# Two more projections by Strassen's scheme, with the result additions in PSUM

### What does this kernel compute?

```python
mod = (silu(cond) @ w_ada + b_ada)
h = rmsnorm(x, g_norm1) * (1.0 + sc1) + sh1
(qa, ka, va, qb, kb, vb, zb, ab, bb, qc, kc, vc, ga, gb, gc) = split_cols(h @ w_in)   # q, k, v, z: 512 columns each; g: 1024
oa = diff_attention(rope(qa), rope(ka), va, ...)      # branch a
ob = bidir_gated_delta(qb, kb, vb, ...)               # branch b, a recurrence over chunks of tokens
oc = neighborhood_attention(qc, kc, vc, ...)          # branch c (latents), dense attention (context)
merged = sigmoid(ga) * (oa @ w_br_a) + sigmoid(gb) * (ob @ w_br_b) + sigmoid(gc) * (oc @ w_br_c)
x = x + gt1 * (merged @ w_out)
x = x + gt2 * expert_choice_ffn(h2, ...)              # 16 experts
```

### What was edited?

`qc` and `kc` leave the plain fill and become the first of six Strassen chunks, so that there are twelve pairs a layer for eight. The result additions that TensorE can make by going on with the sum in a PSUM bank are made there (a product without `start`); three remain on GpSimd, in a pair that had seven. The sums of weight blocks go into the ring in place of a tile of their own. `qc` is written in the order of its grid by several pieces. The first group of the recurrence gets 27 credits where it had 45, two of the hooks take two rotations each, and what does not fit the gaps runs behind the last one.

```diff
-FAST = [("ga", 0), ("ga", 1), ("gb", 0), ("gb", 1)]
-FILL = [("ada", 4), ("ada", 5), ("va", 0), ("ada", 6), ("qc", 0), ("ada", 7), ("fold", 7), ("vc", 0), ("ada", 8), ("qa", 0),
-        ("ada", 9), ("ka", 0), ("ada", 10), ("kc", 0), ("ada", 11), ("fold", 11)] + FAST
+FAST = [("kc", 0), ("qc", 0), ("ga", 0), ("ga", 1), ("gb", 0), ("gb", 1)]
+FILL = [("ada", 4), ("ada", 5), ("va", 0), ("ada", 6), ("ada", 7), ("fold", 7), ("vc", 0), ("ada", 8), ("qa", 0),
+        ("ada", 9), ("ada", 10), ("ka", 0), ("ada", 11), ("fold", 11)] + FAST
...
-STEPS = (8, 7, 7, 7, 8, 8)
+FIRST_STEPS, STEPS = (4, 4, 4, 4, 5, 6), (8, 7, 7, 7, 8, 8)
...
-GAPS |= {(_i, _j): _q for _i in range(5) for _j, _q in enumerate(STEPS)}
+GAPS |= {(_i, _j): _q for _i in range(5) for _j, _q in enumerate(STEPS if _i else FIRST_STEPS)}
...
-        n = min(4, 4 * len(ready) - at)
+        n = min(8 if hook in ((0, 5), (1, 1)) else 4, 4 * len(ready) - at)
...
         if (name, i) == PLAIN[-1] and j == 4:
-            out += [(kind, 0) for kind in ("t3", "t2", "s1", "s2", "t1", "s3", "t4")]
+            out += [(kind, 0) for kind in ("t3", "t2", "s1")]
         if kind_of(name) == "fast":
             g, r = 2 * FAST.index((name, i)) + j // 7, j % 7
+            if (g, r) == (0, 0):
+                out += [("s2", 0), ("t1", 0)]
             if r == 1:
-                out += [("s4", g)]
+                out += [("s3", g), ("s4", g)] + ([("t4", 0)] if g == 0 else [])
             if r == 2:
-                out += [("u2", g), ("c11", g)]
+                out += [("c11", g)]
             if r == 3 and g + 1 < NPAIRS:
-                out += [("s1", g + 1), ("s2", g + 1), ("s3", g + 1)]
+                out += [("s1", g + 1), ("s2", g + 1)]
             if r == 4:
-                out += [("u3", g)]
+                out += [("c22", g)]
             if r == 5:
-                out += [("c12a", g), ("c12", g), ("c22", g)]
-            if r == 6:
-                out += [("c21", g)]
+                out += [("c12", g)]
...
+        def quarter_of(out, a, right, name):
+            row = out[:, 2 * TH * a:2 * TH * a + 2 * TH]
+            if name != "qc":
+                return [(row[:, TH * right:TH * right + TH], lambda x: x[:, 0:TH])]
+            v = row[:, 0:TS].rearrange("p (q r c) -> p r q c", q=NTS, r=GROWS)
+            rows = [(0, TH // GRID_W), (TH // GRID_W, GROWS)][right]
+            n = GRID_W * (rows[1] - rows[0])
+            pieces = [(v[:, rows[0]:rows[1]], lambda x: x[:, 0:n].rearrange("p (r q c) -> p r q c", q=NTS, c=COLS))]
+            return pieces + ([(row[:, TS:], lambda x: x[:, n:TH])] if right else [])
...
                         elif kind == "s2":
                             if g:
                                 pool.wait_ge(sig["unit_computed"], fast_unit(l, g - 1, 2) + 1)
                             else:
-                                pool.wait_ge(sig["rotated_stored"], 16 * len(ROTATED) * (l + 1))
-                            add(S2, S1, A11, ALU.subtract, kind)
+                                pool.wait_ge(sig["rotated_stored"], 16 * (len(ROTATED) * l + 5))
+                            add(S2, A21, A11, ALU.subtract, kind)
...
                     for r, (x, y, need) in enumerate((
-                            (A11, B11, None), (A12, B21, None), (S2, T2, "s2"), (S1, B12, "s1"), (A21, T3, "s3"), (A12, B22, "s4"),
+                            (A11, B11, None), (A12, B21, None), (S2, T2, "s2"), (A21, B12, "s1"), (A11, T3, "s3"), (A12, B22, "s4"),
                             (A22, T4, "t4"))):
...
-                            last = mm(bank[:, 0:TH], x[:, k, :], y[:, k, :], start=k == 0, stop=k == 3)
+                            last = mm(bank[:, 0:TH], x[:, k, :], y[:, k, :], start=r in (0, 1, 3) and k == 0, stop=k == 3,
+                                      skip_group_check=r not in (0, 1, 3))
...
                     elif r == 0:
-                        act.wait_ge(sig["rotated_stored"], 16 * len(ROTATED) * (l + 1))
-                        for d in ((0, 1, 2), (2, 3, 4))[g]:
+                        act.wait_ge(sig["rotated_stored"], 16 * (len(ROTATED) * l + (4, 8)[g]))
+                        for d in ((4, 5, 6), (1, 2, 3))[g]:
                             plain_stored(d)
...
+                    bank = unit(unit_no(l, name, i, j))
+                    if r in (1, 4, 5):
+                        emptied(a_({1: tp2, 4: tu3, 5: ty4}[r], bank[:, 0:TH], ACT.Copy))
+                        return
+                    for x, of_ in quarter_of(out, *{0: (0, 0), 2: (0, 1), 3: (1, 1), 6: (1, 0)}[r], name):
+                        last = a_(x, of_(bank), ACT.Copy)
+                    emptied(last)
```

More of the change, by code:

```diff
@@ L79, in kind_of @@
 def kind_of(name):
-    if name in ("ada", "gc", "va", "vc", "ga", "gb", "wo"):
-        return dict(ada="ada", gc="late", va="tm", vc="tm", ga="fast", gb="fast", wo="wo")[name]
+    if name in ("ada", "gc", "va", "vc", "wo"):
+        return dict(ada="ada", gc="late", va="tm", vc="tm", wo="wo")[name]
+    if name in [n for n, _ in FAST]:
+        return "fast"
     return "br" if name.startswith("br") else "fm"
@@ L117 @@
 FIRST_LATE = PLAN.index(LATE[0])
-PRE_SLOTS = [q % RING for q in range(FIRST_FAST + 1)] + [0, 1, 0, 1, 2] + [q % RING for q in range(PRE_CHUNKS - FIRST_LATE - 2)]
+PRE_SLOTS = [(q + 2) % RING for q in range(FIRST_FAST + 1)] + [q % 2 for q in range(len(FAST))] + [2]
+PRE_SLOTS += [q % RING for q in range(PRE_CHUNKS - FIRST_LATE - 2)]
 SUMS_SLOT = 2
@@ L510, in build @@
         TH = T // 2
[L511 to L515, removed]
+        sets = [xflat[:, o:o + 4 * TH] for o in (2048, 512)]
+        tp2, tu3, ty4 = [xflat[:, o:o + TH] for o in range(2048 + 4 * TH, 2048 + 7 * TH, TH)]
+        S2 = xflat[:, 0:512].rearrange("p (k m) -> p k m", k=4)
+        def quarter_of(out, a, right, name):
[7 more added lines that the diff above has]
+            return pieces + ([(row[:, TS:], lambda x: x[:, n:TH])] if right else [])
         T2, T3, T4 = [ring[SUMS_SLOT][:, 4 * TH * i:4 * TH * i + 4 * TH].rearrange("p (k t) -> p k t", k=4) for i in range(3)]
@@ L709, in store_pair @@
                     to = spill[l, SPILLED.index((name, i))].rearrange("p (h t) -> p h t", h=H)
-                    sp.wait_ge(sig["summed"], task_done(l, "c21", g))
+                    sp.wait_ge(sig["summed"], task_done(l, "c12", g))
+                    sp.wait_ge(sig["unit_emptied"], fast_unit(l, g, 6) + 1)
                     sp.dma_start(to[:, g % 2:H:2, :], sets[g % 2].rearrange("p (a t) -> p a t", a=2))\
@@ L923, in fast_sums @@
                             pool.wait_ge(sig[f"chunk{slot}_loaded"], 16 * n)
[L924 to L928, removed]
+                            add(A21, A21, A22, ALU.add, kind)
                         elif kind == "s2":
@@ L932, in fast_sums @@
                             else:
-                                pool.wait_ge(sig["rotated_stored"], 16 * len(ROTATED) * (l + 1))
-                            add(S2, S1, A11, ALU.subtract, kind)
+                                pool.wait_ge(sig["rotated_stored"], 16 * (len(ROTATED) * l + 5))
+                            add(S2, A21, A11, ALU.subtract, kind)
                         elif kind == "s3":
-                            add(A21, A11, A21, ALU.subtract, kind)
+                            pool.wait_ge(sig["unit_computed"], fast_unit(l, g, 0) + 1)
+                            add(A11, A22, S2, ALU.subtract, kind)
                         elif kind == "s4":
@@ L939, in fast_sums @@
                             add(A12, A12, S2, ALU.subtract, kind)
[L940 to L957, removed]
+                        else:
+                            r, a, right, part = dict(c11=(1, 0, 0, tp2), c22=(4, 1, 1, tu3), c12=(5, 0, 1, ty4))[kind]
+                            pool.wait_ge(sig["unit_emptied"], fast_unit(l, g, r) + 1)
+                            for x, of_ in quarter_of(out, a, right, FAST[g // 2][0]):
+                                last = pool.tensor_tensor(x, x, of_(part), ALU.add)
+                            last.then_inc(sig["summed"], 1)
                 def store_rotated(hook):
@@ L1963, in copy_fast @@
                     elif r == 0:
-                        act.wait_ge(sig["rotated_stored"], 16 * len(ROTATED) * (l + 1))
-                        for d in ((0, 1, 2), (2, 3, 4))[g]:
+                        act.wait_ge(sig["rotated_stored"], 16 * (len(ROTATED) * l + (4, 8)[g]))
+                        for d in ((4, 5, 6), (1, 2, 3))[g]:
                             plain_stored(d)
[L1967 to L1972, removed]
+                    elif g == 0 and r == 1:
+                        plain_stored(7)
+                    elif g and r in (1, 4, 5):
+                        act.wait_ge(sig["summed"], task_done(l, {1: "c11", 4: "c22", 5: "c12"}[r], g - 1))
+                    bank = unit(unit_no(l, name, i, j))
[5 more added lines that the diff above has]
+                    emptied(last)
                 def drain(gap):
```

(1 more changed line is left out.)

### What does the profiler show before the change?

How to read it: one execution, slowest core, us unless ns; L and a number is a source line. 1 busy time by engine, 2 the same in 40 slices (tenths; PEclk the granted TensorE clock), 3 DMA queues, 4 the chain that set the end, 5 groups by cost and what they waited for, 6 DMA issues and landing times.

```text
span 3049.6 us, 49834 instructions
## 1 busy us (share of the span) xinstructions
PE 2957.2 (97%) x21610; PEld 1632.1 (54%) x21610; DVE 1324.0 (43%) x2416; ACT 656.8 (22%) x1549; POOL 552.3 (18%) x630
## 2 busy tenths in 40 slices
PE   7999999999999999999999999999998989999998
PEld 3555667766655444444455546677565554444443
DVE  4459743365564121221254696443756532122123
ACT  3141002244533000000032410122535330000001
POOL 0011007622411000000100100275233110000000
PEclk9999999999999999999999999999999999999999
DMA  6345422432343999999941553324324359999996
GB/s 262 116 152 196 156 104 99 154 139 75 119 174 139 411 400 396 402 399 397 374 192 58 183 185 139 131 89 167 107 75 145 145 201 409 400 405 397 398 405 264
DMA packets 100217, 698.18 MB, mean 229 GB/s; under 512 B 11498, under 2 KB 22806, under 8 KB 64416
## 3 DMA queue, kind: packets, MB, share of 16 engines
q1 hardware_dynamic: 73216, 616.59, 51.4%
q0 software_dynamic: 20736, 62.80, 7.0%
q10 hardware_dynamic: 6048, 15.62, 1.4%
HBM read 619.97 MB, written 74.99 MB: 228 GB/s over the span
## 4 chain that ended last, share of the span: by engine, by line
PE 91%; DVE 4%; ACT 2%; DMA 2%; issue 1%; ACTq 0%; DVEq 0%; POOLq 0%
PE unit L1793 15%; PE work L1796 11%; PE unit L1248 7%; PE unit L1214 7%; PE work L1793 7%; PE unit L1168 7%; PE unit L1226 5%; PE unit L1267 4%; PE unit L1651 4%; PE unit L1608 3%; PE unit L1158 2%; PE unit L1205 2%; PE work L1412 1%; PE work L1182 1%; DVE arena L2706 1%; PE work L1435 1%
## 5 line engine op out<-in xcount | busy, mean ns | idle before, releaser
L2847 DVE SCALAR_TENSOR_TENSOR arena<-work,arena 32x256 f32<-32x256 f32 x128 | 61.7, 482 | 533.5 <-PE work L1796 532.1
L1793 PE MATMUL unit<-ring,arena 128*32 128x512 f32 x2112 | 243.5, 602 | 3.3 <-DVE arena L2835 3.3
L1214 PE MATMUL unit<-hT,ring 128*128 128x512 f32 x512 | 225.3, 593 | 0.0
L1168 PE MATMUL unit<-hT,ring 128*128 128x512 f32 x512 | 222.2, 592 | 0.0
L1121 POOL DMA_INDIRECT moe_sum<-arena,slotu x30 | 43.2, 1440 | 941.8 <-DVE arena L2852 941.8
L2313 ACT ACTIVATE arena<-work 128x512 f32<-128x512 f32 x32 | 19.1, 597 | 822.4 <-PE work L1811 822.4
L1796 PE MATMUL work<-ring,arena 128*32 128x256 f32 x3072 | 183.8, 380 | 2.4 <-DVE arena L2835 2.4
L1168 PEld LDWEIGHTS unit<-hT,ring 128*128 128x128 f32 x512 | 96.2, 190 | 115.8 <-issue 115.3
L1214 PEld LDWEIGHTS unit<-hT,ring 128*128 128x128 f32 x512 | 95.0, 190 | 109.3 <-issue 109.3
L1793 PEld LDWEIGHTS unit<-ring,arena 128*32 128x32 f32 x2112 | 69.9, 111 | 149.2 <-issue 143.5
L1796 PEld LDWEIGHTS work<-ring,arena 128*32 128x32 f32 x3072 | 97.2, 110 | 92.2 <-issue 39.6
(11 more groups left out here) (471 smaller groups left out, 5029.4 us busy)
## 6 DMA issues: line engine op xcount, KB each, us to landing
ring<-in_w_e_up SPq DMA_DIRECT2D x64, 2048.0 KB, 18.5
ring<-in_w_in SPq DMA_DIRECT2D x32, 2048.0 KB, 10.7
arena<-in_w_e_gate SPq DMA_DIRECT2D x32, 2048.0 KB, 16.9
arena<-in_w_e_down SPq DMA_DIRECT2D x32, 2048.0 KB, 19.5
xT<-in_w_e_gate SPq DMA_DIRECT2D x30, 2048.0 KB, 16.5
ring<-in_w_e_down SPq DMA_DIRECT2D x30, 2048.0 KB, 17.6
ring<-in_w_ada SPq DMA_DIRECT2D x24, 2048.0 KB, 9.6
arena<-spill SPq DMA_DIRECT2D x18, 1280.0 KB, 6.4
```

Of the source, the lines that this page charges most:

```text
L1168: last = mm(bank[:, :], w[:, k, m * P:(m + 1) * P], src[:, k, 0:TS], start=k == 0, stop=k == kk - 1)
L1214: last = mm(bank[:, :], w[:, k, m * P:(m + 1) * P], hT[:, k, 0:TS], start=k == 0, stop=k == KD - 1)
L1793: last = mm(big[SLOTP * c:SLOTP * c + SLOTP, :], x[:, s0:s0 + SLOTP], w[:, kk, 512 * (c // 2):512 * (c // 2) + 512], start=k == 0, stop=k ...
L2847: STT(y[SLS:SLS + SLOTP, 256 * c:256 * c + 256], W[5][r, 0:256], gpro[r, e:e + 1], gatep[r, :], ALU.mult, ALU.mult)
```

### What were the times without the change?

| | |
|---|---|
| median of 3 runs | 3052.48 us |
| profiled execution | 3051.51 us, span 3049.6 us |
| TensorE (PE) busy | 2957.2 us, 97% |
| weight loads (PEld) busy | 1632.1 us, 54% |
| VectorE (DVE) / ScalarE (ACT) / GpSimd (POOL) busy | 1324.0 / 656.8 / 552.3 us |
| chain that ended last, TensorE's share | 91% |

### What was predicted before the run?

The prediction took TensorE to bound the kernel where the change acts: 3052.5 us, less 13 for products saved, plus 3 for new waits, gives 3042.5, stated as 3043 us, range 3037 to 3051.

### Faster or slower?

Change in run time: +0.63%.

The changed kernel took 3070.19 us (median of 4 runs, 3069.14 to 3070.83), the kernel before beside it 3051.36 us (median of 4): a ratio of 1.0063, 95% interval 1.0051 to 1.0076. It is slower by 0.6%. The forecast was 3043 us.

What follows compares the result with a forecast made beforehand.

Steps and rivals of the forecast that it cites:

- the products saved: Key and query of the third branch as Strassen chunks: 32.5 us for 35.8 us each on TensorE, four chunks, 13 us saved.
- Sums continued in PSUM cost TensorE nothing: In Strassen's part, additions made in PSUM were claimed to cost TensorE nothing.
- GpSimd kept up: In Strassen's pairs, GpSimd's sums take 7.7 us, where they took 11.1; TensorE needs 16 us and more a pair.
- what comes back: Before the first Strassen pair's third and fourth products, sums and stores make TensorE wait 1 to 2 us a layer, 3 in all.
- the shorter first group: In the recurrence, it only moves fill work later; gaps of four pieces still last about 3.5 us; no cost counted.
- The rival that was named: At Strassen's start, 11.2 us of sums plus stores wholly exposed in both layers: 22 us lost, about 3061 us; slower given 0.09.

### Why was the prediction wrong?

The prediction was 3043 us, faster by 9 us; the kernel got slower by 19 us.

**What was right: the products saved.** It put the saving at 13 us, from 35.8 us of TensorE's time for a plain chunk and 32.5 us for a Strassen chunk. After the change the 672 records of Strassen's part in the first layer, six chunks, take 111.5 + 56.6 + 28.5 = 196.6 us, or 32.8 us a chunk. Sums continued in PSUM cost TensorE nothing (434 ns a record, 435 before), and GpSimd kept up with twelve pairs for eight: TensorE waited 0.2 us in the Strassen line in the whole execution.

**What failed: the step "what comes back", 3 us.** The prediction looked for new waits only where Strassen's part begins, at the third and fourth product of the first pair, and put the new order of the plain chunks and the shorter first group of the recurrence at nothing. There was no wait at those products. The waits stand where it did not look, 29.6 us of idle time in all, at three places in each layer, and after each TensorE works at 1.2 GHz for a while.

**The main cause: two short weight chunks next to each other in a ring of three.** With `qc` and `kc` out of the plain fill, only four long chunks were left to stand between the modulation chunks, and in the new order chunks 6 and 7, and 9 and 10, are neighbours. The load of the long chunk behind such a pair can start only when the long chunk ahead of the pair is done, and has 3.6 us of work to hide behind (and, behind chunk 7, a fold of 1.1 us); it took 8.6 to 9.9 us. TensorE idled 4.6 and 5.1 us in the first layer and 4.3 and 5.4 us in the second, and with the slow clock behind that the stretch of fill that holds both waits grew from 124.55 to 139.53 us in the first layer and from 135.78 to 149.94 us in the second: 29.1 us in all, more than the 19 us lost. Two runs show it. With the second chunk of each pair working on the weights of the first, so that two loads a layer are left out and the long chunks come one place earlier, the changed kernel took 3043.5 us, 0.9979 of the kernel before, and the two stretches were 124.55 and 135.77 us again. And the kernel before with nothing changed but the order, so that these chunks are neighbours, took 3074.5 us, 24 us more than the kernel before beside it.

The prediction had the new order in the diff and the loads' times in the page of the kernel before (10.7 us from issue to landing for a chunk of `w_in`), and treated the order as if only the amount of fill counted. Set beside 3.6 us of work between the loads, those two numbers would have forecast waits of some 6 to 7 us (10.7 - 3.6, less 1.1 where there is a fold) at the four places, which is above the 4.3 to 5.4 us measured but far from nothing. The kernel before even had one such place: `va` stands behind chunks 4 and 5, its load is issued when the long chunk ahead of them is done and takes 7.75 us, and TensorE waited 1.07 us for it in the first layer and 1.48 us in the second.

**The second cause: the update of the state.** The prediction took the shorter first group for harmless, since "the steps' answers from VectorE come back sooner". At the end of that group one came late: two rotations stand ahead of the state on VectorE, GpSimd's large sums begin at the same time, and TensorE idled 4.9 us in each layer. With 18 credits less, of 0.87 us each, the first two groups of the recurrence (L1412, the state products, opens each) should have shrunk from 106.7 to about 91.0 us; they took 98.4 us. By this estimate the place costs 7 us a layer. What it would be worth to mend was not shown: with the late chunks gone, one rotation fewer there gave 3047.4 us, the two large sums cut to a quarter gave 3041.2 us, and both 3044.9 us, against 3043.5 us with neither. Each took its part of the wait away (from 4.9 us to 2.9, to 2.6 and to none). With the sums shortened the fill behind it became 1.7 and 1.9 us quicker in the two layers, and the slow clock took the rest back; with one rotation fewer the slow clock and a new wait of 2.4 us for the stores of the rotated tiles took all of it back (1.7 and 0.9 us slower); with both, new waits for those stores left one layer 0.9 us slower and the other 1.6 us quicker.

**The rival that was named** (the sums and stores wholly exposed, 3061 us) was on the right side with the wrong place.

**What stays open.** With the third wait taken at 7 us, the fill from the first group of the recurrence to the end of its gaps, which is 3 us a layer quicker than before as it is, would be some 10 us a layer quicker, for 6.6 us by the durations of the products; no run shows where these 3 to 4 us a layer lie, and the error of the estimate is among the candidates. Another 3.5 us by which the changed kernel is quicker in the profiles lies outside the stretches that were measured.

### What carries over to other kernels?

In a ring of weight chunks, the load of a chunk has as long as the chunks between it and the last user of its slot; look at that sum of work for every chunk when an order changes, and put the short chunks one by one between long ones. When a change takes long chunks out of a stream it also takes away what short ones hid behind. A wait that is cut in half may give back less than it lost, since the clock falls all the same, or nothing, when another wait takes its place: judge a mended wait by the stretch around it, not by its idle time.

### What did the runs show of the hardware?

VectorE and GpSimd held each other up. An addition of two SBUF tiles on VectorE, 0.69 us alone, took 3.27 us when GpSimd's sum of 3.19 us had begun 0.46 us before it, and 1.24 us when that sum was shortened to 1.16 us; the sum of 3.19 us took 2.90 us in the kernel before, where that addition did not run beside it. A copy between SBUF tiles, 0.43 us alone, took 2.25 and 2.40 us, each to 0.3 us after the end of a sum of 2.9 us. The Trainium skill, page "SBUF — State Buffer", section "Who interferes with whom", says that a VectorE instruction with two SBUF inputs contends with a GpSimd instruction that reads SBUF, and that the order of issue decides which of the two is blocked. This case's trace agrees for the addition: it began second and took the 3.27 us above.

TensorE's clock cost about half as much again as the idle time: in the stretch with the two late chunks 9.8 us idle in the first layer came with 15.0 us lost. Behind a wait of 2.55 us 32 records took 6.40 us for the 3.73 us at full clock (granted clock 0.52 from 370.80 to 376.50 us, so nearly all of it at 1.2 GHz), longer than behind 4.92 us of waiting (5.74 us); shortly ahead of both waits stand eight tiny matmuls and another 0.8 us of idle time.
